# Attention stage of a two-layer encoder: the order of scores, value products and transposes on TensorE

## The chip, the cores and the metric

The kernel runs on one core of one Trainium2 chip. The metric is the time of one execution on the device in microseconds (us), of which the median over the runs is taken. Times of single instructions come from one profiled execution, in us from the start of its span.

## What is computed

The reference is one step of a streaming encoder: two layers over 512 prompt tokens and 32 sample tokens that share all weights. Each layer has a projection, three mixers (a top-k sparse attention A, a forgetting attention B, a pooling mixer C), a gated merge, and a feed-forward block (dense in the first layer, top-2 of 8 experts in the second). The change lies in the two attentions, which the kernel computes in one stage per layer:

```
A: logits = (q @ k.T) * scale, masked to the selected keys; p = softmax(logits); out = p @ v    (6 query heads, 1 key/value head)
B: logits = (q @ k.T) * scale + (cum_q - cum_k), masked causally; p = softmax(logits); out = p @ v   (6 heads)
```

Queries go in tiles of 128 (four prompt tiles, t = 0 to 3, and one sample tile of 32 queries). Prompt tile t sees 128 (t+1) keys, the sample tile 128 past and 32 new keys.

## The kernel before, in words

An **item** is one query tile, one mixer and one head: `items` (L442) lists 60 of them for each layer, in the order t = 3, 2, 1, sample, 0, within a tile first mixer A (m = 0, six heads), then mixer B (m = 1, six heads). The engines are programmed apart and meet at semaphores; the order of the work on each engine is the order in which it is written.

For item i the work is:

- **scores** on TensorE (PE), L992: one fp32 product of 64 rows of contraction and as many columns as there are keys, into PSUM bank `i % 3`. The profile shows each fp32 product as two weight loads and two matmuls. For m = 1 two bf16 products are added to the same bank: the forgetting term (L998) and the causal mask (L1002). `s_ready` tells that the scores are there.
- **maximum** on VectorE (DVE), L1820 or L1823, and `mx_ready`.
- **exp** on ScalarE (ACT), L1408, from the bank to `probs[i % 2]`, after it has waited for `pt_ready` of item i-2, whose transposes read the same buffer. It gives `p_ready`.
- **transposes** on PE, L952 in `transpose_block`: one for each block of 128 keys (four for t = 3, down to one for t = 0; two for the sample tile), from `probs` to PSUM bank `3 + i % 2`. Block 0 waits for `p_ready` of the item and for `pt_evac` of item i-2. The last block gives `pt_ready`.
- **copy** of the transposed probabilities to SBUF on DVE, L1838 (L1835 and L1836 for the sample tile). It stands on DVE behind the maximum of item i+2, waits for `pt_ready`, and gives `pt_evac`.
- **value products** on PE, L976 in `value_block`: one fp32 product (two matmuls of 64 columns) for each block of keys. Block 0 waits for `pt_evac` of the item. The last gives `pv_done`.

After the six heads of a group DVE divides by the row sums (L1845, L1848, `o_evac`), PE transposes the result with three instructions (L1018), and ACT moves it to `oT` (L1396).

PE's loop (L981) is a pipeline over items: step i issues the scores of item i, the transposes of item i-2, the value products of item i-3, and, where item i-4 ends a group, the three L1018 transposes. The transposes are spread: block 0 stands behind the fp32 scores (L995), for m = 1 block 1 stands behind L998 (L1000), and the others alternate with the value products in the loop of L1004. In letters (S scores, N and C the two bf16 products, T transposes, V value products, which are two matmuls each), a step for t = 3 is S T T V T V T V V for m = 0 and S T N T C T V T V V V for m = 1; for t = 2 it is S T T V T V V and S T N T C T V V V; for t = 1 it is S T T V V and S T N T C V V; for t = 0 it is S T V and S T N C V; for the sample tile S T T V V and S T N T C V V.

The stage is followed by the branch products (features, L722), which need the last L1396.

Of the kernel before, what the change touches and what calls it, by code (L numbers as in the profile page):

```python
# [37 lines left out]
SAMPLE = TILES - 1  # L38
# [49 lines left out]
def tok(t):  # L88

    return slice(t * P, t * P + ROWS[t])  # L90
# [99 lines left out]
def encoder_step(nc, t_in, t_out):  # L190
# [15 lines left out]
    with ctx:  # L206
# [237 lines left out]
        def key_blocks(t):  # L444

            if t == SAMPLE:
                return [(0, PAST, "past"), (PAST, DEC, SAMPLE)]
            return [(s * P, P, s) for s in range(t + 1)]
# [238 lines left out]
        def _(pe):  # L687
# [50 lines left out]
            for L in range(DEPTH):  # L738
# [164 lines left out]
                for i, (kind, t) in enumerate(at_groups):  # L903
# [6 lines left out]
                    b = i % 8  # L910
# [31 lines left out]
                def transpose_block(j, b):  # L942

                    if not 0 <= j < NATT or b >= len(key_blocks(items[j][0])):
                        return
                    t = items[j][0]
                    if b == 0:
                        pe.wait_ge(p_ready, base + j + 1)
                        if j >= 2:
                            pe.wait_ge(pt_evac, base + j - 1)  # L950
                    c0, kr, _ = key_blocks(t)[b]
                    last = nc.tensor.transpose(ps[0:kr, 3 + j % 2, b * P:b * P + ROWS[t]],  # L952
                                               probs[j % 2][0:ROWS[t], c0:c0 + kr], ident[0:ROWS[t], 0:ROWS[t]])
                    if j == b == 0:
                        last.then_inc(block_begun, 1)
                    if b == len(key_blocks(t)) - 1:
                        last.then_inc(pt_ready, 1)

                def value_block(j, b):

                    if not 0 <= j < NATT or b >= len(key_blocks(items[j][0])):
                        return
                    t, m, h = items[j]
                    tm = j // AH
                    if b == 0:
                        pe.wait_ge(pt_evac, base + j + 1)
                        if h == 0 and tm >= 2:
                            pe.wait_ge(o_evac, NTM * L + tm - 1)
                    _, kr, src = key_blocks(t)[b]
                    if src == "past":  # L970
                        v = past[:, HD:2 * HD] if m == 0 else past[:, 576 + h * HD:576 + (h + 1) * HD]
                    else:
                        c = AV if m == 0 else BV + h * HD
                        v = z[0:kr, src, c:c + HD]
                    final = b == len(key_blocks(t)) - 1
                    last = mm(ps[0:ROWS[t], 5 + tm % 2, h * HD:(h + 1) * HD], probsT[j % 2][0:kr, b * P:b * P + ROWS[t]],  # L976
                              v, start=(b == 0), stop=final)
                    if final:
                        last.then_inc(pv_done, 1)

                for i in range(NATT + 5):  # L981
                    rest = 0
                    if i < NATT:
                        t, m, h = items[i]
                        r, w = ROWS[t], KW[t]
                        if i >= 3:
                            pe.wait_ge(p_ready, base + i - 2)
                        p0 = (h % 2) * HD
                        qT, kT = (aqT[p0:p0 + HD, h // 2], akT[p0:p0 + HD, :]) if m == 0 else \
                                 (bqT[p0:p0 + HD, h // 2], bkT[p0:p0 + HD, h // 2])  # L990
                        out = ps[0:r, i % 3, 0:w]
                        first = mm(out, qT[:, tok(t)], kT[:, KCOL[t]:KCOL[t] + w], start=True, stop=(m == 0))  # L992
                        if m == 0:
                            first.then_inc(s_ready, 1)
                        transpose_block(i - 2, 0)  # L995
                        rest = 1
                        if m:
                            mm(out, sel[0:3 * 32, h:h + 1].to_broadcast([3 * 32, r]), negcum3[:, KCOL[t]:KCOL[t] + w],  # L998
                               start=False, stop=False)
                            transpose_block(i - 2, 1)  # L1000
                            rest = 2
                            last = mm(ps[0:r, i % 3, w - r:w], identb[0:r, 0:r], cmask[0:r, 0:r], start=False, stop=True)  # L1002
                            last.then_inc(s_ready, 1)
                    for b in range(SAMPLE):  # L1004
                        transpose_block(i - 2, rest + b)
                        value_block(i - 3, b)
                    j = i - 4
                    if 0 <= j < NATT and j % AH == AH - 1:

                        t, m, h = items[j]  # L1010
                        tm = j // AH
                        pe.wait_ge(o_evac, NTM * L + tm + 1)
                        if tm:
                            pe.wait_ge(ot_evac, NTM * L + tm)
                        r = ROWS[t]
                        c = BQ if m else AQ
                        for q in range(3):
                            last = nc.tensor.transpose(ps[:, 7, q * P:q * P + r], z[0:r, t, c + q * P:c + (q + 1) * P],  # L1018
                                                       ident[0:r, 0:r])
                        last.then_inc(ot_ready, 1)  # L1020
# [241 lines left out]
        def _(act):  # L1262
# [38 lines left out]
            for L in range(DEPTH):  # L1301
                def proj_high(name, it, j):

                    high, _, w = proj_parts(name, j)
                    raw = slots[:, ring.slot(name, j), 0:KD * w]
                    act.wait_ge(slot_full[ring.slot(name, j)], ring.full(name, it, j))
                    act.wait_ge(block_begun, ring.released(name, it, j, ZBODY if name[0] == "z" else 2))
                    for half in range(2):
                        c = slice(half * 4 * w, (half + 1) * 4 * w)
                        A(high[:, c], raw[:, c], ACT.Copy).then_inc(pw_high, 1)  # L1310
# [877 lines left out]
```

## Time and profile before

| what | value |
|---|---|
| median of 3 runs | 2594.66 us (2593.61, 2594.66, 2659.35) |
| the profiled execution | 2590.64 us |
| its span (first to last instruction) | 2588.8 us |
| PE busy | 2440.5 us, 94% of the span |
| VectorE busy | 1409.6 us, 54% |
| ScalarE busy | 939.3 us, 36% |
| attention stage, first layer | 423.29 to 541.7 us |
| attention stage, second layer | 1489.03 to 1608 us |

The busy time of an engine is the time in which it has an instruction running; matmuls are pipelined, so their printed durations overlap and the cadence is read from the starts. The granted clock is the share of full speed at which TensorE was let run: 1.00 is 2.4 GHz, 0.50 is 1.2 GHz.

### The profile page before, as it was taken

The numbers are of one execution on the slowest core, as the hardware profiler recorded it, in microseconds if no ns is written. First come the engines' busy times: TensorE is split into PE (matmuls) and PEld (weight loads), VectorE is DVE, ScalarE is ACT, GpSimd is POOL, SyncE is SP. The second block draws the span as 40 slices with busy tenths as digits, with TensorE's granted clock in tenths as the row PEclk, the third lists the DMA queues.
The fourth block names the chain that finished last, engine by engine and source line by source line (L and its number), as shares of the span: only waits on it lengthen the run. The fifth ranks groups of instructions, "written<-read, shape, count | busy, mean of one in ns | idle before, by whom it ended". The sixth has DMA issues, their size and how long they took to land.

```text
span 2588.8 us, 44970 instructions
## 1 busy us (share of the span) xinstructions
PE 2440.5 (94%) x17364; PEld 2286.4 (88%) x17364; DVE 1409.6 (54%) x2604; ACT 939.3 (36%) x1805; POOL 469.4 (18%) x327
## 2 busy tenths in 40 slices
PE   7998998999699999989899899988999999999997
PEld 5998996679699999989799866877999999999997
DVE  4587814543566576423193353432676666667665
ACT  2324312302321122142432132133665665655554
POOL 1333420003000000013334000200330231231230
PEclk8999998879699999989999896985999999999997
DMA  6344210012354454212222000203554554555552
GB/s 242 114 138 139 82 66 13 1 53 89 131 158 148 142 171 141 74 58 70 82 94 87 17 13 13 74 18 116 180 208 163 188 195 169 186 180 180 176 179 89
DMA packets 54183, 300.01 MB, mean 116 GB/s; under 512 B 6502, under 2 KB 6992, under 8 KB 34864
## 3 DMA queue, kind: packets, MB, share of 16 engines
q1 hardware_dynamic: 51632, 290.39, 32.8%
q0 software_dynamic: 2432, 7.94, 1.0%
q8 instruction: 86, 1.41, 0.2%
q14 instruction: 33, 0.27, 0.0%
HBM read 291.81 MB, written 6.49 MB: 115 GB/s over the span
## 4 chain that ended last, share of the span: by engine, by line
PE 54%; issue 37%; DVE 4%; POOL 2%; ACT 2%; DMA 2%; POOLq 0%; SPq 0%; ACTq 0%; DVEq 0%
PE ps L1142 22%; PE ps L832 9%; PE ps L771 6%; PE ps L1122 3%; PE ps L1181 3%; PE ps L722 2%; POOL slotsR L626 2%; PE ps L992 2%; PE ps L976 1%; PE ps L702 1%; DMA pp<-in_ada_w 1%; PE ps L952 1%; DVE gT L1628 1%; PE ps L1100 1%; PE ps L1126 1%
## 5 line engine op out<-in xcount | busy, mean ns | idle before, releaser
L1205 PE MATMUL ps<-hR,wR 128*128 128x272 f32 x2112 | 277.5, 296 | 22.8 <-DVE wR L2060 22.8
L1205 PEld LDWEIGHTS ps<-hR,wR 128*128 128x128 f32 x2112 | 276.4, 195 | 23.1 <-issue 23.1
L832 PE MATMUL ps<-hH,slotsR 128*128 128x272 f32 x1536 | 293.0, 290 | 3.9 <-ACT oT L1359 3.9
L626 POOL TENSOR_TENSOR slotsR<-slots,slotsR 128x1024 fp32r<-128x1024 f32 x64 | 155.8, 2455 | 664.5 <-ACT slotsR L1310 664.5
L832 PEld LDWEIGHTS ps<-hH,slotsR 128*128 128x128 f32 x1536 | 244.3, 190 | 4.5 <-issue 4.5
L1142 PE MATMUL ps<-hg,wR 128*128 128x320 f32 (+1 forms) x1536 | 223.1, 307 | 4.9 <-DVE wR L1984 4.9
L1142 PEld LDWEIGHTS ps<-hg,wR 128*128 128x128 f32 x1536 | 219.7, 205 | 5.3 <-DVE wR L1984 5.3
L832 PE MATMUL ps<-hL,slotsR 128*128 128x272 f32 x768 | 223.5, 291 | 0.0
L626 POOL TENSOR_TENSOR slotsR<-slots,wz 128x1000 fp32r<-128x1000 f32 x36 | 92.6, 2595 | 713.4 <-ACT wz L1310 713.4
L771 PE MATMUL ps<-wz,hH 128*128 128x250 f32 (+1 forms) x720 | 206.9, 287 | 13.8 <-POOL slotsR L626 7.2
L771 PE MATMUL ps<-slotsR,hH 128*128 128x250 f32 (+1 forms) x720 | 205.5, 285 | 0.0
L771 PE MATMUL ps<-wz,hL 128*128 128x250 f32 (+1 forms) x720 | 204.7, 284 | 0.0
L680 POOL TENSOR_TENSOR z<-z 128x160 f32<-128x160 f32 x88 | 103.2, 1172 | 539.8 <-ACT z L1501 539.8
L1552 ACT ACTIVATE wR<-slots 128x1024 fp32r<-128x1024 f32 (+1 forms) x76 | 72.0, 950 | 348.7 <-PE ps L1205 341.4
L1984 DVE TENSOR_TENSOR wR<-slots,wR 128x1024 fp32r<-128x1024 f32 (+2 forms) x162 | 176.6, 1091 | 37.2 <-ACT wR L1471 35.3
L2060 DVE TENSOR_TENSOR wR<-slots,wR 128x1024 fp32r<-128x1024 f32 (+1 forms) x76 | 82.4, 1084 | 168.2 <-ACT wR L1552 167.8
L1471 ACT ACTIVATE wR<-slots 128x1024 fp32r<-128x1024 f32 (+2 forms) x162 | 153.8, 950 | 39.2 <-PE ps L1142 39.2
L1876 DVE SCALAR_TENSOR_TENSOR xT<-ps,mod,xT 128x272 f32<-128x272 f32 (+2 forms) x288 | 98.6, 396 | 114.8 <-PE ps L832 76.4
L1984 DVE TENSOR_TENSOR w_extra<-slots,w_extra 128x1024 fp32r<-128x1024 f32 (+1 forms) x73 | 80.8, 1106 | 144.5 <-ACT w_extra L1471 144.5
L1310 ACT ACTIVATE slotsR<-slots 128x1024 fp32r<-128x1024 f32 x64 | 64.3, 1052 | 230.0 <-DMA slots<-in_out_w 135.0
L832 PEld LDWEIGHTS ps<-hL,slotsR 128*128 128x128 f32 x768 | 145.9, 190 | 0.0
L771 PEld LDWEIGHTS ps<-wz,hH 128*128 128x128 f32 (+1 forms) x720 | 129.6, 180 | 15.7 <-DVE hL L1664 6.8
(324 smaller groups left out, 5079.1 us busy)
## 6 DMA issues: line engine op xcount, KB each, us to landing
slots<-in_moe_gu_w SPq DMA_DIRECT2D x90, 1024.0 KB, 4.9
pp<-in_ada_w SPq DMA_DIRECT2D x88, 512.0 KB, 4.2
slots<-in_moe_down_w SPq DMA_DIRECT2D x64, 704.0 KB, 4.0
slots<-in_gate_w SPq DMA_DIRECT2D x24, 1024.0 KB, 4.9
slots<-in_ffn_gu_w SPq DMA_DIRECT2D x22, 1024.0 KB, 7.2
slots<-in_z_w SPq DMA_DIRECT2D x18, 1000.0 KB, 4.9
slots<-in_ffn_down_w SPq DMA_DIRECT2D x16, 704.0 KB, 5.6
slots<-in_out_w SPq DMA_DIRECT2D x8, 1024.0 KB, 4.8
```

Source lines behind the costliest of these rows:

```text
L626: G.tensor_tensor(low_part[:, c], raw[:, c], high[:, c].bitcast(FP), ALU.subtract).then_inc(pw_split, 1)
L680: G.tensor_tensor(sge[f % 2], sge[f % 2], gcomp, ALU.mult).then_inc(e_gated, 1)
L771: last = mm(ps[0:ROWS[t], t, 0:ZB], h[:, k, tok(t)], w[:, k * ZB:(k + 1) * ZB], start=(k == i == 0), stop=(k == KD - 1 and i == 2))
L832: last = mm(ps[:, 2 * out_pair + a, 0:HALF], w[:, c], r[:, n], start=(k == i == 0), stop=(k == KD - 1 and i == 2))
L1122: last = mm(ps[:, b, part * CAP:(part + 1) * CAP], hTok[:, part, t, k * P:(k + 1) * P], pick[:, t, :], start=(t == 0), stop=(t == TILES - 1))
L1142: last = mm(ps[:, bank, 0:n], wE[u % NWB][:, part, k * P:(k + 1) * P], rhs(k).rearrange("p a n -> p (a n)")[:, 0:n], start=a and part == 0 ...
L1181: last = mm(ps[:, 4 + 2 * (d % 2) + h, 0:HALF], yR[:, d % 2, part, c, :], pickT[:, c, h * HALF:(h + 1) * HALF], start=(i == 0), stop=(i == 3))
L1205: last = mm(ps[:, 2 * out_pair + h, 0:HALF], wR[:, buf, a, k * P:(k + 1) * P], rhs(k, b)[:, c], start=(first and k == 0 and i == 0), stop= ...
L1471: A(wE[u % NWB][:, 0, 0:size], slots[:, j % NSLOT, c0:c0 + size], ACT.Copy).then_inc(w_high, 1)
L1876: last = V.scalar_tensor_tensor(x, ps[:, 2 * pr + hh, a - hh * HALF:b - hh * HALF], mod[:, L, gate + k, s:s + 1], x, ALU.mult, ALU.add)
L1984: V.tensor_tensor(wE[u % NWB][:, 1, 0:size], slots[:, j % NSLOT, c0:c0 + size], wE[u % NWB][:, 0, 0:size].bitcast(FP), ALU.subtract).then_ ...
L2060: V.tensor_tensor(wR[:, w, 1, 0:n], slots[:, j % NSLOT, c0:c0 + n], wR[:, w, 0, 0:n].bitcast(FP), ALU.subtract).then_inc(w_split, 1)
```

## The change

In each step the scores of item i are issued without a break (for m = 1 all three products), then all value products of item i-3, then all transposes of item i-2. The L1018 transposes stay at the end of the step. No instruction is added or removed, and every wait stays with the instruction that had it. In letters, every step is S (N C) V... T...

```diff
                 for i in range(NATT + 5):
-                    rest = 0
                     if i < NATT:
...
                         if m == 0:
                             first.then_inc(s_ready, 1)
-                        transpose_block(i - 2, 0)
-                        rest = 1
                         if m:
                             mm(out, sel[0:3 * 32, h:h + 1].to_broadcast([3 * 32, r]), negcum3[:, KCOL[t]:KCOL[t] + w],
                                start=False, stop=False)
-                            transpose_block(i - 2, 1)
-                            rest = 2
                             last = mm(ps[0:r, i % 3, w - r:w], identb[0:r, 0:r], cmask[0:r, 0:r], start=False, stop=True)
                             last.then_inc(s_ready, 1)
                     for b in range(SAMPLE):
-                        transpose_block(i - 2, rest + b)
                         value_block(i - 3, b)
+                    for b in range(SAMPLE):
+                        transpose_block(i - 2, b)
```

## Rows read from the trace of the kernel before

**Rows 1.** Windows: stretch, then busy us and count per engine, granted clock, DMA.
```profile
423.29:495.69 72.40, 71.60 (x432) 48.98 (x432) 40.96 (x98) 25.39 (x75) 0.00 (x0) 1.00 0.04 12
495.69:537.76 42.07, 42.07 (x202) 26.63 (x201) 16.16 (x82) 12.34 (x52) 0.00 (x0) 0.58 0.00 1
```

**Rows 2.** Waits of PE, 423 to 541.8 us: total, times, longest.
```profile
PE ps L952 <- ACT pp L1408: 0.8, 1, 0.8
```

**Rows 3.** Timeline (start, us, engine, line), a step for t = 3, m = 0, and the next scores.
```profile
427.71 0.44 PE L952 MATMUL ps<-ident,pp 128*128 128x128 f32 x2
...
428.16 0.28 PE L952 MATMUL ps<-ident,pp 128*128 128x128 f32 x1
...
428.44 0.28 PE L952 MATMUL ps<-ident,pp 128*128 128x128 f32 x1
428.56 0.56 PE L976 MATMUL ps<-z,pp 128*128 128x64 f32 x4
428.76 0.69 DVE L1838 COPY pp<-ps 128x512 f32<-128x512 f32 x1 [0.19 <-PE ps L952]
...
429.05 1.12 PE L992 MATMUL ps<-hT,qk 64*128 64x512 f32 x2
...
430.10 0.44 PE L952 MATMUL ps<-ident,pp 128*128 128x128 f32 x2
```

**Rows 4.** Timeline of PE: ends of two steps for t = 3, m = 1.
```profile
441.25 0.78 PE L976 MATMUL ps<-z,pp 128*128 128x64 f32 x6
441.96 1.12 PE L992 MATMUL ps<-hT 64*128 64x512 f32 x2
...
444.58 0.50 PE L1018 MATMUL ps<-ident,z 128*128 128x128 f32 x3
445.01 1.12 PE L992 MATMUL ps<-hT 64*128 64x512 f32 x2
```

**Rows 5.** Timeline of PE at clock 0.50: a step of t = 0, m = 0.
```profile
524.32 0.47 PE L952 MATMUL ps<-ident,pp 128*128 128x128 f32 x1
...
525.05 0.79 PE L992 MATMUL ps<-hT,qk 64*128 64x128 f32 x2
```

**Rows 6.** Timeline of PE at clock 0.50: transposes and bf16 products of the sample tile.
```profile
508.06 0.31 PE L952 MATMUL ps<-ident,pp 32*128 32x32 f32 x1
508.30 0.31 PE L998 MATMUL ps<-negcum,sel 96*32 96x160 bf16 x1
508.55 0.23 PE L952 MATMUL ps<-ident,pp 32*32 32x32 f32 x1
508.71 0.20 PE L1002 MATMUL ps<-cmask,identb 32*32 32x32 bf16 x1
...
517.16 0.36 PE L952 MATMUL ps<-ident,pp 32*128 32x32 f32 x2
517.45 0.42 PE L976 MATMUL ps<-past,pp 128*32 128x64 f32 x2
```

**Rows 7.** Timeline of all engines: the last steps of the first layer's stage.
```profile
537.62 0.42 PE L952 MATMUL ps<-ident,pp 128*128 128x128 f32 x1
...
537.98 0.69 PE L976 MATMUL ps<-z,pp 128*128 128x64 f32 x2
...
538.46 0.42 PE L952 MATMUL ps<-ident,pp 128*128 128x128 f32 x1
...
538.92 0.29 DVE L1838 COPY pp<-ps 128x128 f32<-128x128 f32 x1 [0.55 <-PE ps L952]
...
539.26 0.50 PEld L976 LDWEIGHTS ps<-z,pp 128*128 128x128 f32 x2 [0.25 <-DVE pp L1838]
```

**Rows 8.** Timeline of PE: scores of a t = 1 item and what follows.
```profile
477.91 0.70 PE L992 MATMUL ps<-hT,qk 64*128 64x256 f32 x2
478.54 0.44 PE L952 MATMUL ps<-ident,pp 128*128 128x128 f32 x2
```

**Rows 9.** Groups by form, 423 to 520 us: the copies of DVE.
```profile
L1838 DVE COPY pp<-ps 128x256 f32<-128x256 f32 x12 | 5.0, 419 | 0.0
```

## The prediction, made before the changed kernel ran

> **What bounds the kernel now.** I read the windows of the attention stage first. In the first layer its first three quarters (tiles t = 3, 2, 1) run at full clock and PE is busy without a gap, while DVE is busy for little over half of the time and ACT for a third; the sample tile and t = 0 run mostly at half clock, again with PE busy throughout [rows 1]. The second layer repeats this to 0.1 us in both stretches. Then the waits of PE: in the stage it waits for ACT once, for 0.8 us, right at the start [rows 2]. So the stage goes at the rate at which PE gets through its own list of instructions, and semaphores don't limit it. The change moves no work between engines; it can cost or save only by what one PE instruction costs behind another, and by waits that it makes. The stage is 118 us of each layer, 9% of the kernel, and each us in it is a us of the whole, since the branch products wait for its last item.
>
> **The cadence, read from starts.** In the step of rows 3 a T V pair takes 428.44 - 428.16 = 0.28 us, and the leading T T V takes 428.16 - 427.71 = 0.45, that is 0.17 for the leading T. From the last T 0.12 us go to the first value matmul, and four value matmuls and the change to the scores take 429.05 - 428.56 = 0.49 us [rows 3]. With six value matmuls the same takes 441.96 - 441.25 = 0.71 [rows 4]. So two more matmuls, that is one V behind another V, cost 0.22 us, and the change from V to S is what is left of 0.49: about 0.2. Three transposes of L1018 and their change to S take 445.01 - 444.58 = 0.43 [rows 4]; with the same 0.2 for the change, a T in a run costs 0.11 to 0.12. A T V pair in the alternation (0.28) is thus cheaper than a T in a run and a V in a run (0.11 + 0.22 = 0.33), by **0.05 us**: the first weight load of the V is hidden under the transpose. In a run of V each matmul of 64 columns shows 0.11 us.
>
> The Trainium skill says otherwise of runs: "TensorE: Matmul & The Clock Gate", part 2 (what happens when you issue a matmul), has PE pull each weight load ahead of the running matmul, so the next weights load for nothing. By that rule the alternation would be worth nothing and a run of V would be fast too; the run of six at 0.11 us each doesn't agree. It is a rival below.
>
> **The terms, per layer.**
>
> 1. Alternation lost. Of the pairs in which a V stands right behind a T, a step now has 3 for t = 3 and m = 0, 2 for m = 1; 2 and 1 for t = 2; 1 and 0 for t = 1. Six heads each: 6 x 9 = 54 at full clock. The first instruction after the scores bears the change of shape, whichever it is: a leading T costs 0.05 more (0.17 against 0.11 to 0.12), a leading V at half clock 538.46 - 537.98 = 0.48 against about 0.43 in a run [rows 3, 7]; I let these cancel. 54 x 0.05 = **+2.7 us**. Bounds: 0 (if what is saved comes back at other places) and 54 x 0.08 = 4.3, if the leading V is the dearer by 0.05 in each of 36 steps too.
>
> 2. t = 0, at half clock. Now T, V and the change to S take 525.05 - 524.32 = 0.73 [rows 5]. After: a leading V up to the T, 0.48 [rows 7], then T and change. A T in a run followed by S has no row at half clock; from V and T costs here (0.21 each, twice the full-clock ones) and the full-clock change it is about 0.35. 0.83 against 0.73: +0.10 for each of six; for m = 1, where the leading instruction is a bf16 product, half of that. **+0.9**; bounds 0 and 1.9.
>
> 3. Sample tile, m = 1. Now T to N takes 0.24 and T to C 0.16 [rows 6], as each changes the rows of the array in use or waits for its load; with both T together, two of them with the change behind take 517.45 - 517.16 = 0.29 [rows 6]. 0.40 - 0.29 = 0.11 saved in six steps: **-0.6**. For m = 0 the two T are together already: 0, bounds -0.6 and +0.6. The bounds of m = 1: 0 and -1.2, if N to C is cheap too.
>
> 4. The drain of the pipeline at the end of the stage. Here there are no scores to cover a copy. Now T of the last item starts at 538.46, its copy at 538.92, and the load for its V at 539.26: 0.80 from T to V, and the T of the last two items and the V of the last but one overlap these [rows 7]. After the change V of item 57 stands before T of 58 and V of 58 before T of 59, and each V waits for the copy of a T that has just run. One such round is T to V 0.80 and V to next T 0.48: 1.28. T of item 57 will start about where T of 58 does now (537.62, less 0.17, as one T fewer is ahead of it), so the last V loads at 537.45 + 2 x 1.28 + 0.80 = 540.8 against 539.26. **+1.6**; bounds 1.2 and 2.4.
>
> 5. The new wait: V of item i-3 is now the first thing behind the scores, and its T was the last before them. Behind it on PE stand all T of the step, and ACT's exp of item i waits for those; nobody else. Path: T to copy 428.76 - 428.44 = 0.32 [rows 3], the copy, and 0.06 to the load (539.26 less 538.92 and 0.29) [rows 7]. Cover: change 0.20 and the scores. For t = 3 the copy is 0.69 and the scores are 430.10 - 429.05 = 1.05 [rows 3]: 1.07 under 1.25. For t = 1 the copy is 0.42 [rows 9], scores 478.54 - 477.91 = 0.63 [rows 8]: 0.80 under 0.83. t = 2 lies between (scores about 0.84, copy about 0.55). At half clock the cover doubles and the copy doesn't. So the wait is hidden inside a tile, narrowly for t = 1. It shows where a short item follows a long one, for three steps each: 3 to 2 (1.07 over 1.04) and 2 to 1 (0.93 over 0.83), and from t = 1 to the sample tile, whose scores take about 0.4 us, 160 columns to the 256 of 0.63 (about 0.2 each). With some 0.3 for L1018 waiting for a division that starts later: 0.1 + 0.3 + 0.6 + 0.3, rounded, **+1.3**. Bounds 0 and 3.
>
> DVE's maximum of item i reads as many elements as a copy; it is done some 0.9 us after the scores of t = 3, before the last T of the step (1.3 of V and T), so the copy isn't behind it any more. Exp of item i starts at most 0.3 us later and is used two steps later. Both cost 0. No DMA is issued in the stage that anyone in it waits for.
>
> Sum per layer: 2.7 + 0.9 - 0.6 + 1.6 + 1.3 = 5.9; two layers 11.8 us. Against the profiled execution, 2590.6 + 11.8 = 2602.4; the median lies 4.0 above that execution, so **2606 us**. The low bounds give 0 + 0 - 1.8 + 1.2 + 0 = -0.6 per layer, the high ones 4.3 + 1.9 + 0.6 + 2.4 + 3 = 12.2: 2593 to 2619. A change under 2% (52 us) is about what can't be told from none here.
>
> **Rivals.**
>
> *The alternation is worth nothing and the waits stay hidden* (the order is inert but for the drain and t = 0): 1.6 + 0.9 - 0.6 = 1.9 per layer, 2598. For it: waits are hidden inside each tile by my own count. Against it: the 0.05 us is in every step I read. 17%.
>
> *Loads run ahead in runs of V*, as the page has it: then each V matmul would take the 0.06 us of the one hidden in a T V pair (0.28 - 0.11 - 0.11). 108 V per layer at 0.12 instead of 0.17 (54 of them) and 0.22 (54): -8.1 in place of +2.7, so -4.9 per layer, 2585, faster by 10 us. Against it: the runs that exist now don't do it [rows 4]. 2%.
>
> *The clock falls earlier.* The granted clock is 0.58 in the sample and t = 0 stretch, whose PE is busy all the time with small instructions [rows 1]. If t = 1 fell as well: its twelve steps of about 1.5 us (scores 0.63, leading T 0.17, T V 0.28, V 0.22, change 0.2) would take about 1.7 times as long, as most but not all of a step scales with the clock: 18 x 0.7 = 12.6 per layer, 2606 + 25 = 2631. The Trainium skill ("TensorE: Matmul & The Clock Gate", part 4) holds that transposes don't count as PE activity the way matmuls do; the change bunches them. Against it: each step still has the same mix, and t = 1 held full clock with it. 5%.
>
> *The copies come late*, the one that can make it slower by more than 2%. Place: V's wait for `pt_evac`. If DVE did each copy one maximum (about 0.4 to 0.7 us, as a copy) later than I have it, the cover, over by 0.03 to 0.2, would fail in every step at full clock: 36 steps x 0.5, and some 0.25 in 24 others, 24 per layer, +48 on top: 2654. It decides from 0.2 us of delay on. Against it: DVE is idle for half of the stage [rows 1]. 3%.
>
> **Chances.** The forecast has 73%, the inert order 17%, the clock 5%, late copies 3%, fast runs 2%. For 8 in 10 the range takes the forecast's bounds but for their corners and most of the inert case: 2596 to 2618. Faster by over 2%: 1%; within: 96%; slower: 3%.
>
> **What would show it.** Step times of t = 3, m = 0 of 2.39 + 0.15 and of t = 1 unchanged; value matmuls behind scores at 0.11 each; a PE wait for L1838 at the changes of tile and twice at the end; the stage longer by 5.9 us in each layer. If PE waits for DVE in each step, the cover is misjudged; if the clock falls at another tile, the terms at half clock are.

## The result, and the profile after

| | before | changed |
|---|---|---|
| median | 2588.03 us (13 runs) | 2599.6 us (13 runs, 2595.01 to 2602.14) |
| ratio of the fast runs, 95% interval | | 1.0044 [1.0033, 1.0056] |
| profiled execution | 2590.64 us | 2600.12 us |

The changed kernel is slower by 0.44%, some 11 us (8.5 to 14.5 by the interval); the forecast was 11.8 us. Of the 13 runs of before, two of 2649 and 2659 us are disturbed and left out of the ratio. The forecast time was 2606 us and the measured median is 6.4 us lower. That is the starting point and not the change: the forecast stood on a median of 2594.66 us from three runs, and thirteen runs give 2588.03.

The windows of the first layer's stage, changed kernel: tiles 3, 2 and 1; the six m = 0 steps of the sample tile, cut where the clock falls; then the rest up to the branch products. They answer to [rows 1].

```profile
419.72:494.06 74.34, 73.47 (x432) 47.69 (x432) 42.72 (x97) 25.39 (x75) 0.00 (x0) 1.00 0.04 11
494.06:497.55 3.49, 3.10 (x20) 1.80 (x20) 2.12 (x8) 1.52 (x6) 0.00 (x0) 1.00 0.00 0
497.55:504.54 6.99, 6.99 (x34) 3.68 (x34) 2.70 (x16) 1.80 (x7) 0.00 (x0) 0.50 0.01 2
504.54:544.40 39.86, 37.23 (x163) 23.08 (x161) 14.26 (x62) 9.97 (x42) 0.00 (x0) 0.50 0.00 1
```

The first stretch was 72.40 us and is 74.34. PE is idle in it for 0.87 us, before for 0.80, so nearly all of the 1.9 us is longer steps and not waits of which PE is charged. In the second stretch PE is idle for 0.4 us. After it everything runs at half clock. The waits of PE from 415 to 545 us (total, times, longest) have one row that the kernel before doesn't have, and its three waits are all at the end of the stage:

```profile
PE ps L976 <- DVE pp L1834: 1.2, 3, 0.4
```

PE's steps, changed kernel: t = 3, m = 0, then t = 3, m = 1 (timeline of all engines, first layer). They answer to [rows 3] and [rows 4].

```profile
425.62 1.12 PE L991 MATMUL ps<-hT,qk 64*128 64x512 f32 x2
425.73 0.69 DVE L1834 COPY pp<-ps 128x512 f32<-128x512 f32 x1 [0.72 <-PE ps L952]
426.68 1.10 PE L976 MATMUL ps<-z,pp 128*128 128x64 f32 x8
427.62 0.61 PE L952 MATMUL ps<-ident,pp 128*128 128x128 f32 x4
428.15 1.12 PE L991 MATMUL ps<-hT,qk 64*128 64x512 f32 x2
...
430.69 1.12 PE L991 MATMUL ps<-hT 64*128 64x512 f32 x2
431.74 0.39 PE L995 MATMUL ps<-negcum,sel 96*128 96x512 bf16 x1
431.97 0.22 PE L997 MATMUL ps<-cmask,identb 128*128 128x128 bf16 x1
432.03 1.05 PE L976 MATMUL ps<-z,pp 128*128 128x64 f32 x8
432.92 0.61 PE L952 MATMUL ps<-ident,pp 128*128 128x128 f32 x4
433.46 1.12 PE L991 MATMUL ps<-hT 64*128 64x512 f32 x2
```

The m = 0 step takes 428.15 - 425.62 = 2.53 us (before 2.39). Its eight value matmuls take 427.62 - 426.68 = 0.94: seven at 0.11 and a leading one at 0.16. The copy ends at 426.42, the values start at 426.68, so a copy of 0.69 is covered, as worked out. The m = 1 step takes 2.77 (before 2.71), and here the leading bf16 product takes only 431.97 - 431.74 = 0.23. In the middle of a step of the kernel before it took 440.68 - 440.46 = 0.22:

```profile
440.46 0.38 PE L998 MATMUL ps<-negcum,sel 96*128 96x512 bf16 x1
440.68 0.27 PE L952 MATMUL ps<-ident,pp 128*128 128x128 f32 x1
```

The entry to the sample tile, changed kernel, all engines:

```profile
494.05 0.46 PE L991 MATMUL ps<-hT,qk 64*32 64x160 f32 x2
494.16 0.42 DVE L1834 COPY pp<-ps 128x256 f32<-128x256 f32 x1 [0.25 <-PE ps L952]
494.64 0.66 PE L976 MATMUL ps<-z,pp 128*128 128x64 f32 x4
495.13 0.39 PE L952 MATMUL ps<-ident,pp 128*128 128x128 f32 x2
495.45 0.46 PE L991 MATMUL ps<-hT,qk 64*32 64x160 f32 x2
```

The same place in the kernel before:

```profile
495.69 0.46 PE L992 MATMUL ps<-hT,qk 64*32 64x160 f32 x2
496.07 0.44 PE L952 MATMUL ps<-ident,pp 128*128 128x128 f32 x2
496.35 0.56 PE L976 MATMUL ps<-z,pp 128*128 128x64 f32 x4
496.83 0.46 PE L992 MATMUL ps<-hT,qk 64*32 64x160 f32 x2
```

In the changed kernel the values start 0.06 us after the copy ends (494.16 + 0.42) and 0.59 after the start of the scores; before, the next instruction started 0.39 after it. That is a delay of 0.2 us in each of the first steps, which take 1.40 us (before 1.15). The other 0.05 is the V that no longer stands behind a T.

The end of the stage, changed kernel, answering to [rows 7]:

```profile
537.91 0.42 PE L952 MATMUL ps<-ident,pp 128*128 128x128 f32 x1
538.37 0.29 DVE L1834 COPY pp<-ps 128x128 f32<-128x128 f32 x1 [0.35 <-PE ps L952]
...
538.71 0.69 PE L976 MATMUL ps<-z,pp 128*128 128x64 f32 x2 [0.38 <-DVE pp L1834]
539.19 0.42 PE L952 MATMUL ps<-ident,pp 128*128 128x128 f32 x1
...
540.00 0.69 PE L976 MATMUL ps<-z,pp 128*128 128x64 f32 x2 [0.39 <-DVE pp L1834]
540.48 0.42 PE L952 MATMUL ps<-ident,pp 128*128 128x128 f32 x1
...
541.29 0.69 PE L976 MATMUL ps<-z,pp 128*128 128x64 f32 x2 [0.38 <-DVE pp L1834]
```

Three rounds, one behind the other, of 1.29 us. Before, PE had a transpose or a value product to run beside each of these copies, and no wait for them is charged to it.

Time of each group of six steps (us, start of its first scores to start of the next group's), the same in both layers to 0.1 us but for the row of the sample tile. The groups are worked out from the starts of L992 (before) and L991 in the first trace of each kernel. "T then V" is a kernel of the experiments, "alternate" the one of whole_alt.

| group | before | changed | T then V | alternate |
|---|---|---|---|---|
| t = 3, m = 0 | 10.53 | 10.97 | 10.81 | 10.39 |
| t = 3, m = 1 | 16.63 | 16.94 | 16.63 | 15.81 |
| t = 2, m = 0 | 12.46 | 13.17 | 12.82 | 12.18 |
| t = 2, m = 1 | 13.33 | 13.36 | 13.04 | 12.48 |
| t = 1, m = 0 | 9.46 | 10.13 | 9.55 | 9.17 |
| t = 1, m = 1 | 10.00 | 9.76 | 9.44 | 9.16 |
| sample, m = 0 | 7.42, 7.94 | 10.48, 10.27 | 7.08, 7.59 | 7.84, 8.42 |
| sample, m = 1 | 13.33 | 12.56 | 12.62, 12.69 | 13.33 |
| t = 0, m = 0 | 10.06 | 10.37 | 10.07 | 10.28 |
| t = 0, m = 1 (five steps) | 9.49 | 9.11 | 8.57 | 8.57 |
| last scores to branch products | 6.34 | 7.79 | 6.08 | 6.07 |
| whole stage | 119.04, 119.56 | 124.64, 124.42 | 116.71, 117.29 | 115.29, 115.89 |

What is left over is the clock in the sample tile's first group: in this trace it fell 3.5 and 3.7 us after the first sample scores, before 6.4 and 5.6.

### The profile page after: what moved, and what is told of

Read it like the earlier page. It is cut to its first block, busy times and chain, and to the rows that moved or that the text cites. A ratio compares the mean times of both kernels' runs of the same rounds, so it can differ in the third digit from the quotient of the medians.

```text
span 2598.3 us, 44970 instructions
## 1 busy us (share of the span) xinstructions
PE 2448.8 (94%) x17364; PEld 2284.2 (88%) x17364; DVE 1417.5 (55%) x2604; ACT 939.0 (36%) x1805; POOL 469.2 (18%) x327
## 3 DMA queue, kind: packets, MB, share of 16 engines
q0 software_dynamic: 2432, 7.94, 1.0%
## 4 chain that ended last, share of the span: by engine, by line
PE 57%; issue 36%; POOL 2%; DVE 2%; ACT 2%; DMA 0%; POOLq 0%; DVEq 0%; ACTq 0%; SPq 0%
PE ps L1138 22%; PE ps L771 9%; PE ps L832 9%; PE ps L1118 3%; PE ps L1177 3%; PE ps L722 2%; POOL slotsR L626 2%; PE ps L991 2%; PE ps L976 2%; PE ps L702 1%; PE ps L952 1%; PE ps L1096 1%; PE ps L1122 1%; PE ps L734 0%; PE ps L1160 0%
```

## The experiments

All ratios are to the kernel before, run on the same chip. The theory: the changed order costs what PE's instructions cost behind each other (a weight load of V hidden under T, 0.05 us), plus waits for copies where a short item follows a long one and at the end; and the early fall of the clock is caused by the change (A) or is chance (B). The letters stand for what the text of each run says they do.

**The kernel before, again.** No edit.

> The kernel before once more, for a second trace. Theory A (the changed order makes the clock fall earlier in the sample tile's m = 0 steps): the clock falls again about 6 us after the first scores of the sample tile in each layer (6.4 and 5.6 in the first trace), and that group takes 7.4 to 7.9 us. Rival B (where the clock falls is chance of the run, and the order has no part in it): the fall moves by some us, and a group of 10 us can come up here too. All groups at full clock repeat to 0.1 us under both.

Measured: 2583.9 us. All groups repeat to 0.1 us, but sample m = 0 takes 7.70 and 7.91, and the clock falls 6.0 and 5.7 us after its first scores. The whole execution is 6.7 us shorter than the first profiled one with the same stages: the difference is in unchanged code, most of it in the stretch between the stages (946.7 against 942.6 us, of it 123.6 against 112.7 at half clock). So one execution says little below 0.3%, and the stages must be compared by their rows.

**The end alternated as before.**

```diff
+                    if i >= NATT:
+                        for b in range(SAMPLE):
+                            transpose_block(i - 2, b)
+                            value_block(i - 3, b)
+                    else:
...
```

> The changed kernel, but the steps behind the last scores alternate T and V as before. Theory A: the time from the first scores of the last item to the branch products goes from 7.79 back to 6.34 us in each layer, 2.9 us in all, and nothing else moves: ratio to before 1.0033. Rival (the copies are late for another reason than the missing scores): the tail stays above 7 us.

Measured: ratio 1.0030 [1.0014, 1.0046]; the end takes 6.50 us in both layers (6.34 expected). PE, weight loads and copies at the end of the first layer's stage, this kernel:

```profile
541.58 0.63 PE L952 MATMUL ps<-ident,pp 128*128 128x128 f32 x2
542.04 0.51 DVE L1839 COPY pp<-ps 128x128 f32<-128x128 f32 x2 [0.35 <-PE ps L952]
...
542.38 0.69 PE L976 MATMUL ps<-z,pp 128*128 128x64 f32 x2 [0.17 <-DVE pp L1839]
...
543.66 0.50 PEld L976 LDWEIGHTS ps<-z,pp 128*128 128x128 f32 x2 [0.25 <-DVE pp L1839]
```

Two copies now follow each other and one wait of 0.17 us is left of three of 0.38. 1.3 us of the 1.45 are the missing overlap at the end. In its second layer the sample group took 8.13 us, not 10.3, with the same code up to there: the clock fell at 7.5 us. That spoke for chance.

**Transposes first, then values.**

```diff
                     for b in range(SAMPLE):
-                        value_block(i - 3, b)
-                    for b in range(SAMPLE):
                         transpose_block(i - 2, b)
+                    for b in range(SAMPLE):
+                        value_block(i - 3, b)
```

> The changed kernel with the two blocks exchanged: scores, all transposes, all value products. Runs of T and V are as long as in the changed kernel, but a copy has the scores and the other item's transposes to hide behind. Theory A: steps of t = 3, m = 0 take 2.49 us (2.39 before, 2.53 changed: two of three alternations are lost), t = 1, m = 0 1.39 as before; no PE wait for DVE at the changes of tile; tail 6.3; the sample tile's m = 0 group back at 7.4 to 8 us if the waits for copies made its clock fall early. Some +1.5 us per layer against before: 1.001. Rival (bunched transposes alone make the clock fall early): that group stays at 10 us or more.

Measured: ratio 0.9998 [0.9983, 1.0013], with stages 2.3 us shorter than in the first trace of before, not longer by 1.5 as expected. Two stages shorter by 2.3 us would give a ratio of 0.9982, at the edge of the interval, so the whole time neither shows this gain nor rules it out. A step of t = 3, m = 0, PE:

```profile
428.33 1.12 PE L991 MATMUL ps<-hT,qk 64*128 64x512 f32 x2
429.38 0.66 PE L952 MATMUL ps<-ident,pp 128*128 128x128 f32 x4
429.88 1.00 PE L976 MATMUL ps<-z,pp 128*128 128x64 f32 x8
430.81 1.12 PE L991 MATMUL ps<-hT,qk 64*128 64x512 f32 x2
```

2.48 us: the m = 0 step came out as expected (2.49), and PE waits for DVE in the stage only at its start and at its last division, as before. What I missed is m = 1: its groups at full clock are each shorter than in the changed kernel by 0.3 us, and from t = 2 on the m = 1 groups are shorter than before too. Steps of t = 2, m = 1 take 2.12 us and took 2.17; both have one V behind a T, so the 0.05 is what the scores in one piece save. The end takes 6.08: the cover is back. The sample group is back at 7.1 and 7.6, so runs of T alone don't bring the early fall.

**The copies covered in the sample tile's first six steps only.**

```diff
+                    if NATT * 3 // 5 <= i < NATT * 7 // 10:
+                        for b in range(SAMPLE):
+                            transpose_block(i - 2, b)
+                        for b in range(SAMPLE):
+                            value_block(i - 3, b)
+                    else:
...
```

`NATT` is 60, so these are the steps 36 to 41.

> The changed kernel, but in the six steps with the m = 0 scores of the sample tile the transposes stand ahead of the value products, so that the copies have more to hide behind. T and V stay in runs. Theory A: steps 36 to 38 take 1.15 us in place of 1.40, PE waits for no copy there, the clock falls 6 us or more after the first sample scores, and the group takes 7.1 to 7.6 us in place of 10.3: 2 to 3 us less per layer, ratio to before 1.002 to 1.003. Theory B (the early fall is chance, or comes with runs of T whatever the waits): the step times come down, but the fall stays at 3.5 us in at least one layer and the group is above 9 us.

Measured: ratio 1.0024 [1.0011, 1.0036]. PE at the entry, first layer:

```profile
500.54 0.46 PE L991 MATMUL ps<-hT,qk 64*32 64x160 f32 x2
500.92 0.44 PE L952 MATMUL ps<-ident,pp 128*128 128x128 f32 x2
501.20 0.59 PE L976 MATMUL ps<-z,pp 128*128 128x64 f32 x4
501.71 0.46 PE L991 MATMUL ps<-hT,qk 64*32 64x160 f32 x2
```

The first step is 1.17 us instead of 1.40. Of the 0.23, 0.05 is a V that is behind a T again; the rest is the wait, which is gone. But the clock fell at 4.5 us in the first layer (group of 8.71) and at 7.1 in the second (7.11). Theory A had 6 or more in both, so it falls: without the waits an early fall can still come. The ratio came out as Theory A had it, with one early fall and one late. Two stages don't tell whether the waits make the early fall more frequent.

**The changed kernel three more times, the one before once more.** No edits.

> The changed kernel once more, for a second trace. Of its four stages seen so far with this order at the sample tile (two in its own trace, two in the one with the old tail) the clock fell 3.5 to 3.7 us after the first sample scores in three and 7.5 us after in one; with the order before it fell 5.6 to 6.4 us after in four of four. Theory A (the waits at the entry to the sample tile bring the fall forward, in the stretch in which it is decided): 3.5 to 3.7 in both layers, group of 10.2 to 10.5 us. Theory B (chance of the run, no part of the order): anything from 3.5 to 7.5. All groups at full clock repeat to 0.1 us.

> A third trace of the changed kernel. With its order at the entry to the sample tile the clock has fallen 3.5 to 3.7 us after the first sample scores in three stages and 7.5 to 7.9 us in three. Theory C (the order leaves the fall at one of two points, 4 us apart, by chance, with 10.3 or 8.1 us for the group): one of the two in each layer, nothing between. Theory B' (the time is spread evenly): something near 5.5.

> A fourth trace of the changed kernel, as the third: 3.5 to 4.5 or 7.1 to 7.9 us by theory C, near 5.5 by B'.

> A third trace of the kernel before. Theory C: its shorter stage puts the same point of fall 5.6 to 6.4 us after the first sample scores in both layers again, and the group takes 7.4 to 8 us. Theory B': it too shows a fall below 4.5 or above 7.

The third traces and the fourth come from another chip than the second ones. Measured, first layer / second layer:

| trace | clock falls, us after the first sample scores | group, us | stage, us |
|---|---|---|---|
| before, first | 6.4 / 5.6 | 7.42 / 7.94 | 119.04 / 119.56 |
| before, second | 6.0 / 5.7 | 7.70 / 7.91 | 119.31 / 119.51 |
| before, third | 7.0 / 6.2 | 7.08 / 7.54 | 118.69 / 119.16 |
| changed, first | 3.5 / 3.7 | 10.48 / 10.27 | 124.64 / 124.42 |
| changed, second | 7.9 / 7.6 | 7.92 / 8.11 | 122.07 / 122.26 |
| changed, third | 3.6 / 3.7 | 10.40 / 10.31 | 124.56 / 124.48 |
| changed, fourth | 7.3 / 4.3 | 8.25 / 9.90 | 122.40 / 124.06 |

The window of that group in the second trace of the changed kernel, first layer, and in the fourth, second layer:

```profile
496.36:504.30 7.94, 7.55 (x53) 4.36 (x52) 4.69 (x23) 3.33 (x13) 0.00 (x0) 1.00 0.01 2
```

```profile
1562.59:1572.49 9.90, 9.51 (x53) 5.04 (x52) 4.82 (x23) 3.32 (x13) 0.00 (x0) 0.72 0.00 0
```

The same 53 matmuls take 7.9 us at a granted clock of 1.00 and 9.9 at 0.72. With the changed order the fall comes at 3.5 to 4.3 us or at 7.3 to 7.9, five times and three in eight stages; with the one before at 5.6 to 7.0, six times in six. The second trace of the changed kernel rules Theory A out, and both of its traces after that fit Theory C. The third trace of before fits C less well: its 7.0 us and its group of 7.08 lie outside what C gave.

Counted from the first scores of the whole stage, both kernels have falls at 78 to 79 us (77.8 to 78.7 and 78.0 to 79.4), and the changed one also at 81.6 to 82.3. The changed order brings the sample tile 1.95 us later into the stage (74.34 against 72.40), so at 78 us the tile has run for less long, and there the clock falls in some stages and not in others. That this shift is the reason is an argument and not shown. The other kernels bear it out as far as they go. In the twelve stages in which the sample tile starts at 74.3 us (those eight, and the two each with the old end and with the covered copies), seven falls come 3.5 to 4.5 us after its first scores and five 7.1 to 7.9. In the twelve in which it starts at 69.2 to 72.4 (before, T then V, and the two kernels below), all come 5.5 to 7.2 after. For a start at 69.2 that is 74.7 to 76.0 us into the stage, so 78 us is not a fixed time either. No kernel moved the start of the sample tile and left everything else, and why a fall comes at two places and not between was not tried. The mean of the group is 9.46 us changed and 7.60 before.

The mean stage is 123.6 us changed (eight) and 119.2 before (six): 4.4 us per layer, 8.8 in all. That is the lower edge of the measured 8.5 to 14.5; what may be left to 11.4 lies in unchanged code, whose stretches vary by several us from run to run, and wasn't settled.

**Scores in one piece, then alternation from the first block.**

```diff
                     for b in range(SAMPLE):
-                        value_block(i - 3, b)
-                    for b in range(SAMPLE):
                         transpose_block(i - 2, b)
+                        value_block(i - 3, b)
```

> Scores of an item in one piece as in the changed kernel, but then T and V of the two items alternate from the first block (T V T V ...). Theory A (a load of V is hidden behind T, worth 0.05 us a pair, and a bf16 product leads more cheaply than a T): t = 3 steps 2.34 (m = 0) and 2.57 (m = 1) against 2.39 and 2.71 before; t = 1 steps 1.34 and 1.47 against 1.39 and 1.61. The sample tile about as in the changed kernel. Some -3.4 us per layer, -7 in all: ratio 0.997. Rival (the 0.05 comes only where a T T stands ahead, or the gain at full clock is lost to more changes of array shape in the sample tile): 1.000.

Measured: ratio 0.9973 [0.9959, 0.9987], faster than before by 0.27%; stages 3.7 us shorter. The sample m = 1 group missed: it stays at the 13.33 us of before, where I expected about the 12.56 of the changed kernel. Its steps, PE, with one weight load:

```profile
429.14 1.12 PE L991 MATMUL ps<-hT,qk 64*128 64x512 f32 x2
430.19 0.33 PE L952 MATMUL ps<-ident,pp 128*128 128x128 f32 x1
430.36 0.33 PE L976 MATMUL ps<-z,pp 128*128 128x64 f32 x2
430.52 0.28 PE L952 MATMUL ps<-ident,pp 128*128 128x128 f32 x1
430.53 0.31 PEld L976 LDWEIGHTS ps<-z,pp 128*128 128x128 f32 x2
...
431.48 1.12 PE L991 MATMUL ps<-hT,qk 64*128 64x512 f32 x2
...
434.87 0.39 PE L995 MATMUL ps<-negcum,sel 96*128 96x512 bf16 x1
435.10 0.22 PE L997 MATMUL ps<-cmask,identb 128*128 128x128 bf16 x1
```

2.34 us a step, as forecast from 0.05 us for each V behind a T. The number of instructions is that of the changed kernel; only their neighbours differ, and the step is 0.19 us shorter. This is the direct test of the cadence, and the four kernels make a series. With 0, 1, 3 and 4 value products behind a transpose, a step of t = 3, m = 0 takes 2.53 (changed), 2.48 (T then V), 2.39 (before) and 2.34 us: 0.05 for each. It also tests the rival that loads run ahead in runs of V: they don't, or the alternation would have nothing to give. The rows of the loads agree. Here the load for V starts at 430.53, 0.01 us after the matmul of the transpose; inside the run of eight of the changed kernel a load starts 0.05 us after the matmul ahead of it:

```profile
426.95 0.39 PE L976 MATMUL ps<-z,pp 128*128 128x64 f32 x2
427.00 0.30 PEld L976 LDWEIGHTS ps<-z,pp 128*128 128x128 f32 x2
```

**The same, but blocks where an item of the sample tile takes part.**

```diff
+                    if any(0 <= j < NATT and items[j][0] == SAMPLE for j in (i - 3, i - 2)):
+                        for b in range(SAMPLE):
+                            transpose_block(i - 2, b)
+                        for b in range(SAMPLE):
+                            value_block(i - 3, b)
+                    else:
                         for b in range(SAMPLE):
                             transpose_block(i - 2, b)
                             value_block(i - 3, b)
```

> A version that should beat both: scores of an item in one piece; T and V alternate, T first; but where an item of the sample tile is among the two, all T come first and then all V, since there each change between T and V changes the rows of the array in use. Expected per layer against before: the full-clock groups -3.2 us and t = 0, m = 1 -0.9 and the tail -0.3, as with alternation everywhere; the sample tile -0.3 and -0.7 in place of +0.4 and 0, as with T then V everywhere; t = 0, m = 0 0 in place of +0.2. Some -5.4 per layer, -11 in all: ratio 0.9958. Rival (the sample tile's part is lost to an earlier fall of the clock): 0.997.

Measured: ratio 0.9968 [0.9957, 0.9979], 2580.51 us: the lowest median of all, with 0.9958 expected. The sample m = 1 group takes 12.69 us (13.33 with alternation), t = 0, m = 0 takes 10.07; stages of 114.43 and 114.45 us, 4.8 under the mean of before. The sample m = 0 group took 7.83 and 7.85 us, where T then V had 7.08 and 7.59: the clock fell at 5.5 us, and this part of the expected gain was lost to that. The intervals of this kernel and of whole_alt overlap, so which of the two is faster is not shown; the stages are shorter here by 1.1 us.

## Why the prediction was right, and where it was not

The bound, the sign and the places were right: 11.8 us forecast, 11.4 measured by the ratio. That the numbers lie so close is in part luck. The forecast was 5.9 us for each stage, and the stages grew by 4.4 on the mean. Of these, the terms that were forecast make up some 3.3 and an earlier fall of the clock, which the sum didn't hold, some 1.1. What is left to 11.4 lies in unchanged code or in the scatter of the runs. Per layer, forecast and measured:

| term | forecast | measured |
|---|---|---|
| 1, alternation lost | +2.7 | about +1.8 |
| 2, t = 0 | +0.9 | -0.1 |
| 3, sample tile, m = 1 | -0.6 | -0.77 |
| 4, the end | +1.6 | +1.45 |
| 5, waits for copies | +1.3 | about +0.9 |
| the clock in the sample tile | none | about +1.1 |
| stage | +5.9 | +4.4 |

- **Alternation lost.** The six groups at full clock are longer by 1.9 us, of which about 0.3 is the wait of term 5 at the entry of t = 1; three more steps with a lost pair lie in the sample group. For m = 0 the steps are longer by 0.14, 0.10 and 0.05, as counted (0.15, 0.10, 0.05). For m = 1 I had 0.10, 0.05 and 0 and they show +0.06, 0 and -0.04. The sentence that failed is "the first instruction after the scores bears the change of shape, whichever it is". A leading T pays 0.05 and a leading V pays 0.05 (0.94 for eight value matmuls), but a leading bf16 product pays 0.01. That is worth -0.04 in each m = 1 step.
- **t = 0.** The m = 1 steps take 0.08 less instead of 0.05 more, the same mistake, larger at half clock. The m = 0 steps with t = 0 blocks take 0.10 more, as worked out, but there are three and not six: in the first three steps of the group PE still works on blocks of the sample tile, and these steps are unchanged. The groups give +0.3 and -0.4.
- **Sample tile, m = 1.** Right in kind and near in size. For m = 0 I had 0; what came is under term 5 and the clock.
- **The end.** By the mechanism as worked out, in rounds of 0.80 and 0.48 us, and undoing it alone gave 1.3 back.
- **Waits for copies.** Inside a tile none shows, as worked out. At the entry of t = 1 the values start 0.72 us after the scores (474.16 to 474.88 in the changed kernel's trace), 0.09 late against 0.10 forecast; at the sample tile they are 0.2 late, as forecast. The 0.3 for L1018 did not come: a step with its three transposes is longer than its neighbours by 0.34 us before and 0.33 changed.
- **The clock.** A rival with 5% placed an earlier fall at t = 1, which kept full speed. A smaller one came in the sample tile. Its first group is 1.9 us longer on the mean. The first three steps, at full clock, account for 0.7 of that (4.18 us against 3.48: the waits and the lost pairs), which leaves some 1.1 for the clock. I had read the second layer of the kernel before as a repeat of the first to 0.1 us in both stretches. Its whole stage is 0.5 us longer (119.56 against 119.04), all of it in that group, where the clock fell at 5.6 and not at 6.4 us; this was the sign that the fall moves.

Of the signs named ahead, the step of t = 3, m = 0, the value matmuls at 0.11 and the waits at the end came (three, not two). The steps of t = 1 were to be unchanged and moved by +0.05 (m = 0, which term 1 itself had) and -0.04 (m = 1). At the changes of tile the delay is there, but the view of waits charges none to PE.

The Trainium skill ("TensorE: Matmul & The Clock Gate", part 2) has weight loads pulled ahead of running matmuls where the row groups don't conflict or the load goes to the background weight buffer. This trace agrees behind a transpose and disagrees in a run of 64-column fp32 products: 0.11 us for each matmul there, against 0.06 for the second matmul of a product behind a transpose. Which of the page's two conditions fails in the run is not shown. The Trainium skill (the same page, part 4) also says that transposes don't count as busy time of TensorE the way matmuls do. No run here settles that: with transposes in runs the clock fell at 7.2 and 6.2 us in T then V, no earlier than before, and at 4.5 and 7.1 with the covered copies.

## What to carry to other kernels

On an engine that is never idle, order has a price of its own: read it from the starts of neighbouring instructions in the trace, in each pairing that the new order makes, and treat each kind of first instruction after a change of shape apart. In a software pipeline, ask what stands between a producer and its consumer on the bounding engine, above all where a short item follows a long one and where the last scores are gone. Here scores in three pieces were cheaper issued whole (0.05 us a step), and value products of 64 columns were cheaper each behind a transpose (0.05 us each). And when a sum of terms meets the measured time, compare term by term before trusting it.

## What the runs showed of the hardware

- A value product (two fp32 matmuls of 64 columns, 128 x 128 weights) costs 0.22 us behind another and 0.17 behind a transpose; eight matmuls after a change of shape take 0.94.
- A bf16 product of 512 columns that follows fp32 scores of 64 rows takes 0.23 us, though the array's rows change from 64 to 96, and 0.22 behind a transpose; a transpose or an fp32 product behind the scores pays 0.05 us more than in a run.
- In a stage whose PE is busy nearly all the time the granted clock still fell to 0.50 (1.2 GHz) in every trace once the items had 32 queries. In twelve stages in which these items started 74.3 us after the first scores the fall came 3.5 to 4.5 or 7.1 to 7.9 us later, in twelve with a start at 69.2 to 72.4 us 5.5 to 7.2 later.
- The same program, the kernel before, spends 112.7 to 124.6 us at 1.2 GHz in one stretch of unchanged code between the stages (three traces, 942.6 to 947.1 us long).
